# Hyena and pooling block on eight cores: last u projection tapped row by row, filter network moved to directly behind the norm

## Chip, cores and metric

One Trainium2 chip, eight cores; each core computes one of the eight batch elements, and they exchange nothing. The metric is the device time of the slowest core in microseconds.

## The reference, cut to what matters

```
h    = rms_norm(x, g_norm)                                # x: 2048 x 1024 per batch element
proj = h @ w_in + b_in
uc   = centred_short_conv(proj[..., :3072], conv_w, conv_b)     # three taps along the sequence
x0, x1, v = uc[..., :1024], uc[..., 1024:2048], uc[..., 2048:]
k_fwd, k_bwd = implicit_filters(L, ...)                   # three sine layers, one matmul, decay
v    = bidir_long_conv(v * x1, k_fwd, k_bwd, hyena_d)     # by FFT
y_h  = v * x0 * silu(hy_z)
y_p  = multiscale_pool_mixer(pl_in, ...) * silu(pl_z)
x    = x + (gates[0] * (y_h @ w_hyena_out) + gates[1] * (y_p @ w_pool_out)) @ w_out
return rms_norm(x, g_final)
```

## The kernel before, in words

Everything is written by hand: one program per engine, each instruction in the order in which it stands, with semaphores between engines. TensorE (PE) multiplies, ScalarE (ACT) and VectorE (DVE) work element by element, POOL and SP mostly issue DMAs.

The sequence is kept in four phases: row r holds the positions 4m + r, 512 columns of the free axis. The 1024 channels are on partitions, 128 at a time, and are done in four quarters `q` of 256 channels, two blocks `cc` of 128 each. Ahead of the quarters stand the norm of x, its transposes (`transpose_x`, `gain`) and the first two layers of the filter network (`filt(0)` to `filt(3)`); the third layer is `filt(4)` to `filt(7)`, one for each row of 512 positions. A `filt` is a matmul on PE, `filt_arg` on ACT, a range reduction in two instructions on DVE, and `filt_sin` on ACT. `first_words` (ACT) and `net_words` (DVE) then split its result into words of bf16, from which `time_filter` multiplies the filters; `decay` (ACT) gives their factor, `filter_evac` (DVE) takes them out of PSUM, and `negate` (ACT) makes negative copies of half of them.

A quarter runs so. `u_proj(q, cc, w)` is the projection of x1 (w = 0) or v (w = 1), four rows of eight matmuls. ACT brings each row from PSUM to a padded buffer (`u_evac`, line 917), and when all four are there makes the centre tap and the bias for the whole block in one instruction of 2048 columns (`u_center`, line 931). DVE adds the two outer taps in four instructions (`u_conv`, line 1254: two of 1536 columns, two of 512, since a row's neighbour is another row) and multiplies x1 by v (`u_product`, line 1271, four rows). PE transposes the product (`u_transpose`, line 533), ACT copies it out of PSUM (`u_copy`, line 937), and the transform by `cosines` and `sines` can start: it waits for all copies, filters and negations. Beside it PE does `x0_proj` (x0, banks 4 to 7), whose rows ACT evacuates (`x_evac`, line 950) and centres (`x_center`, line 958), and DVE convolves (`x0_conv`, line 1254 again). The sines wait for the first sums of the cosines on DVE (`cos_level1`, lines 1297 and 1298), which stand behind `x0_conv`. After the transforms come butterflies and products on DVE, the pooling branch, the inverse transform, and the next quarter. After quarter 3 the gates and output projections follow.

The order around the change is that of the four loops `for q in range(4)` at lines 689 (PE), 1041 (ACT) and 1370 (DVE), with quarter 0 written apart, since the filter network lies in it. In quarters 1 to 3 ACT does `x_evac`, `x_center`, `u_copy(q, 0)`, `u_copy(q, 1)`:

```
                    x_evac(q, 0, range(4))
                    x_center(q, 0)
                    u_copy(q, 0)
                u_copy(q, 1)
```

POOL loads weights; line 1526 lets it load the pool weights of quarter 0 when all words are split, and after that it clears the pads of x0. SP loads the pool bands once all 16 filters of a quarter are multiplied (line 432).

## Time and profile before

| what | us |
|---|---|
| median of 3 runs (1049.04 to 1051.73) | 1050.9 |
| the profiled execution | 1048.65 |
| its span on the slowest core | 1045.9 |
| spans of the eight cores | 1039.3 to 1045.9 |
| PE busy | 961.1 (92%) |
| DVE busy | 681.2 (65%) |
| ACT busy | 448.3 (43%) |

Times in the trace count from the start of the span on the slowest core. A busy share is a mean over stages with different limits; a seam between stages, where PE waits, is read from the chain of waits and the timeline. The TensorE clock granted by the chip stands in a view of stretches: 1.00 is 2.4 GHz, 0.50 is 1.2 GHz.

### The profile page before, as it was taken

The page shows a single profiled execution, that of the slowest core. Times are in us where ns is not written, and L with a number is a line of the kernel's source. Part 1 is how long each engine was busy: PE and PEld are TensorE (multiplying, and loading weights), DVE is VectorE, ACT ScalarE, POOL GpSimd, SP SyncE. Part 2 cuts the span into 40 slices and gives each one's busy share as a digit, 9 for nine tenths or more (in the row PEclk, how much of TensorE's full clock was granted, in tenths as well). Part 3 has the DMA queues.
Part 4 walks back from the last instruction along what each step waited for, and adds up shares of the span by engine and source line. Part 5 has one row for each costly group of instructions (what it writes and reads, how often), then busy time and mean ns, then how long its engine had stood idle before and what let it go on. Part 6 is the DMA issues. An engine that isn't in the chain of part 4 may idle for free.

```text
span 1045.9 us, 15742 instructions; the slowest of 8 cores (1039.3 to 1045.9 us)
## 1 busy us (share of the span) xinstructions
PE 961.1 (92%) x5600; PEld 543.8 (52%) x5600; DVE 681.2 (65%) x797; ACT 448.3 (43%) x666; POOL 74.2 (7%) x107
## 2 busy tenths in 40 slices
PE   2598899899999999989989998999999999999997
PEld 0443487644468644457764446865434444444343
DVE  2949779996849996876999684999611212122276
ACT  5856733446742444754244574244212121221243
POOL 3100000000000000000000000000000001343200
PEclk9998999999989999989999998999999999999999
DMA  8901311465211176111146621107692307031097
GB/s 270 228 14 21 60 42 41 127 154 138 41 41 45 38 202 152 59 26 61 41 104 172 143 40 40 43 22 200 156 254 67 68 1 161 1 57 25 23 296 245
DMA packets 34084, 102.50 MB, mean 98 GB/s; under 512 B 3731, under 2 KB 5589, under 8 KB 31960
## 3 DMA queue, kind: packets, MB, share of 16 engines
q1 hardware_dynamic: 20526, 77.40, 23.5%
q0 software_dynamic: 12896, 23.60, 14.3%
q8 instruction: 46, 0.75, 0.3%
q10 hardware_dynamic: 586, 0.50, 0.2%
q14 instruction: 30, 0.25, 0.1%
HBM read 109.35 MB, written 15.73 MB: 120 GB/s over the span
## 4 chain that ended last, share of the span: by engine, by line
PE 61%; DVE 21%; issue 9%; ACT 5%; DMA 3%; DVEq 0%; ACTq 0%; POOLq 0%; SPq 0%
PE ps L468 59%; DVE s_AR L1360 3%; DVE s_AR L1329 3%; DMA s_PW<-yps 2%; DVE s_AR L1352 1%; DVE s_AR L1342 1%; DVE s_AR L1340 1%; DVE s_AR L1321 1%; DVE s_AR L1322 1%; ACT s_AR L937 1%; DVE s_AR L1351 1%; DVE s_AR L1319 1%; DVE s_AR L1320 1%; DMA s_AR<-filt_w 1%; PE ps L479 1%
## 5 line engine op out<-in xcount | busy, mean ns | idle before, releaser
L468 PE MATMUL ps<-s_AR 128*128 128x256 bf16 (+1 forms) x2304 | 356.3, 313 | 14.5 <-ACT s_AR L937 7.0
L468 PEld LDWEIGHTS ps<-s_AR 128*128 128x128 bf16 x2304 | 227.3, 99 | 134.9 <-issue 24.0
L468 PE MATMUL ps<-s_HT,s_AR 128*128 128x512 bf16 x1024 | 234.4, 381 | 3.6 <-DVE s_HT L1213 2.6
L468 PE MATMUL ps<-s_HT,s_PW 128*128 128x512 bf16 x768 | 176.1, 382 | 6.8 <-ACT s_PW L1020 6.8
L468 PEld LDWEIGHTS ps<-s_HT,s_AR 128*128 128x128 bf16 x1024 | 100.6, 98 | 127.1 <-issue 8.5
L1254 DVE SCALAR_TENSOR_TENSOR s_AR<-s_AR,s_cw 128x1536 f32<-128x1536 f32 x96 | 118.9, 1280 | 17.6 <-ACT s_AR L931 10.3
L468 PEld LDWEIGHTS ps<-s_HT,s_PW 128*128 128x128 bf16 x768 | 75.3, 98 | 94.4 <-issue 9.4
L1434 DVE TENSOR_TENSOR s_AR<-ps,s_AR 128x512 bf16<-128x512 f32 x32 | 22.1, 692 | 93.7 <-PE ps L468 93.7
L1441 DVE TENSOR_TENSOR s_AR<-ps,s_AR 128x512 f32<-128x512 f32 x32 | 22.1, 692 | 88.4 <-PE ps L468 88.4
L468 PE MATMUL ps<-s_PW,s_AR 128*128 128x512 bf16 x256 | 61.5, 386 | 2.3 <-DMA s_PW<-yps 2.3
L1135 ACT ACTIVATE s_AR<-ps,s_bin 128x512 f32<-128x512 f32 x32 | 22.0, 687 | 88.5 <-PE ps L468 88.5
L468 PE MATMUL ps<-s_PW,s_HT 128*128 128x256 bf16 x512 | 59.2, 273 | 0.0
L1244 DVE TENSOR_TENSOR s_AR<-ps,s_AR 128x512 bf16<-128x512 f32 x64 | 41.0, 689 | 26.4 <-PE ps L468 26.1
L1127 ACT ACTIVATE s_AR<-ps,s_bin 128x512 f32<-128x512 f32 x32 | 21.9, 687 | 83.6 <-PE ps L468 83.6
L917 ACT ACTIVATE s_AR<-ps,s_bin 128x512 f32<-128x512 f32 x64 | 42.2, 683 | 34.6 <-PE ps L468 34.5
L468 PEld LDWEIGHTS ps<-s_PW,s_HT 128*128 128x128 bf16 x512 | 50.1, 98 | 6.6
L998 ACT ACTIVATE s_AR<-ps 128x1024 f32<-128x1024 f32 x16 | 16.4, 1025 | 79.7 <-DVE s_AR L1360 64.7
L468 PEld LDWEIGHTS ps<-s_PW,s_AR 128*128 128x128 bf16 x256 | 25.2, 99 | 33.5 <-issue 4.1
L987 ACT ACTIVATE s_AR<-ps 128x1024 f32<-128x1024 f32 x16 | 16.4, 1024 | 60.9 <-PE ps L468 60.9
L1553 POOL TENSOR_TENSOR s_AR<-s_AR 128x512 bf16<-128x512 f32 x32 | 36.9, 1152 | 73.1 <-DVE s_AR L1441 73.1
L1360 DVE TENSOR_TENSOR s_AR<-s_AR 128x512 bf16<-128x512 f32 x64 | 40.0, 687 | 1.7
L468 PE MATMUL ps<-s_WB,s_HA 128*128 128x512 bf16 x128 | 38.1, 379 | 1.9 <-DVE s_AR L1244 1.9
(118 smaller groups left out, 1022.5 us busy)
## 6 DMA issues: line engine op xcount, KB each, us to landing
s_AR<-ftab SPq DMA_DIRECT2D x32, 512.0 KB, 3.4
s_AR<-itab SPq DMA_DIRECT2D x16, 1024.0 KB, 11.7
s_AR<-x SPq DMA_DIRECT2D x16, 512.0 KB, 17.1
s_PW<-w_in POOLq DMA_DIRECT2D x16, 512.0 KB, 8.9
s_PW<-x SPq DMA_DIRECT2D x16, 512.0 KB, 7.4
out<-s_PW SPq DMA_DIRECT2D x16, 512.0 KB, 4.9
s_AR<-w_in POOLq DMA_DIRECT2D x8, 512.0 KB, 14.2
yhs<-s_AR SPq DMA_DIRECT2D x4, 1024.0 KB, 6.2
```

The source lines that it names most:

```text
L468: last = e.matmul(out, lhsT=l, rhs=r, start=(start and i == 0), stop=(stop and i == len(pairs) - 1))
L917: e.activation(out=prow(pb, r), in_=bank(r), func=AF.Identity, bias=bin_sb[:, chunk:chunk + 1], scale=1.0).then_inc(u_ev, 1)
L987: e.activation(out=X3[:, 0:4, 0:256], in_=ps[:, 1024:2048].rearrange("p (s c) -> p s c", s=4), func=AF.Copy).then_inc(kx_c, 1)
L1127: e.activation(out=tms(n), in_=bank(2 * (n % 4) + 1), func=AF.Sigmoid, bias=bin_sb[:, 56 + n // 4:57 + n // 4], scale=1.0).then_inc(g_sg, 1)
L1135: e.activation(out=tms(n), in_=bank(2 * (n % 4) + 1), func=AF.Sigmoid, bias=bin_sb[:, 48 + n // 4:49 + n // 4], scale=1.0).then_inc(h_sg, 1)
L1244: e.tensor_tensor(out=KU[:, 0:2, ch, :], in0=bank(4 + ch % 4).rearrange("p (s c) -> p s c", s=2), in1=dec(n).unsqueeze(1).to_broadcast([12 ...
L1254: e.scalar_tensor_tensor(out=dst, in0=src, scalar=w, in1=dst, op0=ALU.mult, op1=ALU.add).then_inc(done, 1)
L1329: e.tensor_tensor(out=M3, in0=Z3[:, :, 256:512], in1=Z3[:, :, 0:256], op=ALU.mult).then_inc(pm, 1)
L1360: e.tensor_tensor(out=Yv[:, fc, y0:y0 + 2, :], in0=a, in1=b, op=op).then_inc(ly, 1)
L1434: e.tensor_tensor(out=mg(n // 4)[:, (n % 4) * 512:(n % 4 + 1) * 512], in0=bank(2 * (n % 4)), in1=tms(n), op=ALU.mult).then_inc(g_m1, 1)
L1441: e.tensor_tensor(out=tmt(n), in0=bank(2 * (n % 4)), in1=tms(n), op=ALU.mult).then_inc(h_tp, 1)
L1553: e.tensor_tensor(out=mg(n // 4)[:, ts], in0=tmt(n), in1=mg(n // 4)[:, ts], op=ALU.add).then_inc(h_mg, 1)
```

## The change

Four things are done.

In every quarter the last u projection, `u_proj(q, 1, 1)`, gets a function of its own, `u_last`. ACT evacuates a row and makes the centre tap of that row at once, in instructions of 512 columns; DVE adds the outer taps in eight instructions of 512 columns and multiplies each row as soon as its taps are in, in the order 1, 0, 2, 3 (`LAST`), in which PE transposes and ACT copies them.

In quarters 1 to 3 PE does the first row of `x0_proj`, the transposes of block 0, the other three rows, and the transposes of block 1. ACT does its evacuations and copies in that order, and `x_center` comes behind the last `u_copy`.

In quarter 0 `filt(4)` and `filt(5)` stand directly behind the transposes of x, `filt(6)` and `filt(7)` behind the first row of the first projection; sines and words go ahead of the evacuations.

Also in quarter 0 the first four time filters are multiplied, and evacuated, ahead of the last u projection; filters 4 to 11 stand behind the transposes of block 0, filters 12 to 15 behind those of block 1. ACT's decays are ordered likewise. `x0_proj(0, 0)` waits for the evacuation of these four filters, and filters 4 to 7 for the evacuation of x0.

The counters move with it: `u_cv` counts 20 instead of 16 in a quarter, `u_c0` 7 instead of 4.

```diff
             def u_transpose(q, cc):
...
-                for g in range(4):
-                    n = 4 * (2 * q + cc) + g
+                for i in range(4):
+                    n = 4 * (2 * q + cc) + i
+                    g = LAST[i] if cc else i
...
             for a in range(16):
                 transpose_x(a)
+            filt(4)
+            filt(5)
...
                 if q == 0:
-                    u_proj(0, 0, 0)
-                    filt(4)
-                    filt(5)
-                    u_proj(0, 0, 1)
+                    u_proj(0, 0, 0, range(1))
                     filt(6)
                     filt(7)
+                    u_proj(0, 0, 0, range(1, 4))
+                    u_proj(0, 0, 1)
                     u_proj(0, 1, 0)
+                    for ch in range(4):
+                        time_filter(0, ch)
                     u_proj(0, 1, 1)
-                    x0_proj(0, 0, range(1))
+                    x0_proj(0, 0, range(4))
                     u_transpose(0, 0)
-                    x0_proj(0, 0, range(1, 4))
-                    for ch in range(16):
+                    for ch in range(4, 12):
+                        time_filter(0, ch)
+                    u_transpose(0, 1)
+                    for ch in range(12, 16):
                         time_filter(0, ch)
...
                     u_proj(q, 1, 0)
                     u_proj(q, 1, 1)
-                    x0_proj(q, 0, range(4))
+                    x0_proj(q, 0, range(1))
                     u_transpose(q, 0)
-                u_transpose(q, 1)
+                    x0_proj(q, 0, range(1, 4))
+                    u_transpose(q, 1)
...
+            def u_last(q):
+                g = 2 * q + 1
+                chunk = 16 + g
+                for r in range(4):
+                    e.wait_ge(u_mm, 8 * g + 5 + r)
+                    if r == 0:
+                        e.wait_ge(u_cv, 20 * q + 8)
+                        e.wait_ge(u_c0, 7 * q + 2)
+                        e.wait_ge(u_mul, 4 * g)
+                    e.activation(out=prow(pbv, r), in_=bank(r), func=AF.Identity,
+                                 bias=bin_sb[:, chunk:chunk + 1], scale=1.0).then_inc(u_ev, 1)
+                    e.wait_ge(u_ev, 8 * g + 5 + r)
+                    e.activation(out=av[:, 512 * r:512 * (r + 1)], in_=prow(pbv, r), func=AF.Identity,
+                                 bias=cb_sb[:, chunk:chunk + 1], scale=cw_sb[:, 24 + chunk:25 + chunk]).then_inc(u_c0, 1)
...
                 if q == 0:
-                    u_evac(0, 0, 0)
-                    u_center(0, 0, 0)
-                    filt_arg(4)
-                    filt_arg(5)
-                    u_evac(0, 0, 1, range(1))
                     filt_sin(4)
...
-                    for ch in range(16):
+                    for ch in range(4, 12):
+                        decay(0, ch)
+                    u_copy(0, 1)
+                    for ch in range(12, 16):
                         decay(0, ch)
                     for ch in range(8, 16):
                         negate(0, ch)
...
-                    u_evac(q, 1, 1)
-                    u_center(q, 1, 1)
-                    x_evac(q, 0, range(4))
-                    x_center(q, 0)
+                    u_last(q)
+                    x_evac(q, 0, range(1))
                     u_copy(q, 0)
-                u_copy(q, 1)
-                if q == 0:
-                    x_center(0, 0)
+                    x_evac(q, 0, range(1, 4))
+                    u_copy(q, 1)
+                x_center(q, 0)
...
+            def u_last(q):
...
+                e.wait_ge(u_c0, c + 2)
+                tap(1, prow(pbv, 0), w0)
+                tap(0, prow(pbv, 1), w2)
+                e.wait_ge(u_c0, c + 3)
+                e.wait_ge(u_cv, n + 1)
+                tap(1, prow(pbv, 2), w2)
+                tap(2, prow(pbv, 1), w0)
+                e.wait_ge(u_cv, n + 3)
+                product(1)
+                e.wait_ge(u_cv, n + 2)
+                e.wait_ge(u_c0, c + 4)
+                tap(0, pbv[:, 1538:2050], w0)
+                e.wait_ge(u_cv, n + 4)
+                tap(2, prow(pbv, 3), w2)
+                e.wait_ge(u_cv, n + 5)
+                product(0)
+                tap(3, prow(pbv, 2), w0)
+                e.wait_ge(u_cv, n + 6)
+                product(2)
+                e.wait_ge(u_cv, n + 7)
+                tap(3, pbv[:, 1:513], w2)
+                e.wait_ge(u_cv, n + 8)
+                product(3)
```

ACT, quarter 1, from the evacuations of the last u projection to the transform. Before (line 917 evacuates u, 931 is the centre tap, 950 and 958 the same for x0, 937 copies the transposes, 983 is the first copy of the transform):

```order
L917 ACTIVATE s_AR<-ps,s_bin 128x512 [waits u_mm,u_cv,u_c0]
L917 ACTIVATE s_AR<-ps,s_bin 128x512 [waits u_mm] x3
L931 ACTIVATE s_AR<-s_AR,s_cb,s_cw 128x2048 [waits u_ev,u_mul]
L950 ACTIVATE s_AR<-ps,s_bin 128x512 [waits x_mm,x_pad]
L950 ACTIVATE s_AR<-ps,s_bin 128x512 [waits x_mm] x3
L958 ACTIVATE s_AR<-s_AR,s_cb,s_cw 128x2048 [waits x_ev,k_ev]
L937 ACTIVATE s_AR<-ps 128x4x128 [waits u_tr] x8
L983 ACTIVATE s_AR<-ps 128x512 [waits f_c,u_mul]
```

And now (959 and 962 are `u_last`, 982 and 990 x0, 969 the copies, 1015 the transform), of the four pairs of `u_last` the last:

```order
L959 ACTIVATE s_AR<-ps,s_bin 128x512 [waits u_mm]
L962 ACTIVATE s_AR<-s_AR,s_cb,s_cw 128x512 [waits u_ev]
L982 ACTIVATE s_AR<-ps,s_bin 128x512 [waits x_mm,x_pad]
L969 ACTIVATE s_AR<-ps 128x4x128 [waits u_tr] x4
L982 ACTIVATE s_AR<-ps,s_bin 128x512 [waits x_mm] x3
L969 ACTIVATE s_AR<-ps 128x4x128 [waits u_tr] x4
L990 ACTIVATE s_AR<-s_AR,s_cb,s_cw 128x2048 [waits x_ev,k_ev]
L1015 ACTIVATE s_AR<-ps 128x512 [waits f_c,u_mul]
```

The copies of both blocks now stand ahead of x0's centre tap, and three evacuations of x0 between them.

DVE, quarter 1, from the taps of the last u projection to those of x0. Before (line 1254 taps, 1271 products):

```order
L1254 SCALAR_TENSOR_TENSOR s_AR<-s_AR,s_cw 128x1536 [waits u_c0]
L1254 SCALAR_TENSOR_TENSOR s_AR<-s_AR,s_cw 128x512
L1254 SCALAR_TENSOR_TENSOR s_AR<-s_AR,s_cw 128x1536 [waits u_cv]
L1254 SCALAR_TENSOR_TENSOR s_AR<-s_AR,s_cw 128x512 [waits u_cv]
L1271 TENSOR_TENSOR s_AR<-s_AR 128x512 [waits u_cv]
L1271 TENSOR_TENSOR s_AR<-s_AR 128x512 x3
```

And now (1312 taps, 1317 products):

```order
L1312 SCALAR_TENSOR_TENSOR s_AR<-s_AR,s_cw 128x512 [waits u_c0]
L1312 SCALAR_TENSOR_TENSOR s_AR<-s_AR,s_cw 128x512
L1312 SCALAR_TENSOR_TENSOR s_AR<-s_AR,s_cw 128x512 [waits u_c0,u_cv]
L1312 SCALAR_TENSOR_TENSOR s_AR<-s_AR,s_cw 128x512
L1317 TENSOR_TENSOR s_AR<-s_AR 128x512 [waits u_cv]
L1312 SCALAR_TENSOR_TENSOR s_AR<-s_AR,s_cw 128x512 [waits u_cv,u_c0]
L1312 SCALAR_TENSOR_TENSOR s_AR<-s_AR,s_cw 128x512 [waits u_cv]
L1317 TENSOR_TENSOR s_AR<-s_AR 128x512 [waits u_cv]
L1312 SCALAR_TENSOR_TENSOR s_AR<-s_AR,s_cw 128x512
L1317 TENSOR_TENSOR s_AR<-s_AR 128x512 [waits u_cv]
L1312 SCALAR_TENSOR_TENSOR s_AR<-s_AR,s_cw 128x512 [waits u_cv]
L1317 TENSOR_TENSOR s_AR<-s_AR 128x512 [waits u_cv]
```

Four taps in two sizes have become eight of one, with the products between them.

ACT, quarter 0, from the evacuation of x0 to the transform; before (897 decays, 901 negations):

```order
L950 ACTIVATE s_AR<-ps,s_bin 128x512 [waits x_mm] x3
L897 ACTIVATE s_AR<-s_PD,s_negt 128x256 [waits ld_dlt,x_nd,x_na]
L897 ACTIVATE s_AR<-s_PD,s_negt 128x256 x7
L897 ACTIVATE s_AR<-s_PD,s_negt 128x256 [waits k_ev] x8
L901 ACTIVATE s_AR<-s_AR 128x2x256 [waits k_ev] x8
L937 ACTIVATE s_AR<-ps 128x4x128 [waits u_tr] x4
L958 ACTIVATE s_AR<-s_AR,s_cb,s_cw 128x2048 [waits x_ev,k_ev]
```

And now (912 decays, 916 negations):

```order
L982 ACTIVATE s_AR<-ps,s_bin 128x512 [waits x_mm] x3
L969 ACTIVATE s_AR<-ps 128x4x128 [waits u_tr] x4
L912 ACTIVATE s_AR<-s_PD,s_negt 128x256 x4
L912 ACTIVATE s_AR<-s_PD,s_negt 128x256 [waits k_ev] x4
L969 ACTIVATE s_AR<-ps 128x4x128 [waits u_tr] x4
L912 ACTIVATE s_AR<-s_PD,s_negt 128x256 [waits k_ev] x4
L916 ACTIVATE s_AR<-s_AR 128x2x256 [waits k_ev] x8
L990 ACTIVATE s_AR<-s_AR,s_cb,s_cw 128x2048 [waits x_ev,k_ev]
```

The second block's copies have moved from behind the negations to ahead of the last four decays; the first four decays stand further up.

## Rows read from the trace of the kernel before

**Rows 1.** Head of the page.
```profile
span 1045.9 us, 15742 instructions; the slowest of 8 cores (1039.3 to 1045.9 us)
```

**Rows 2.** Chain that ended last, quarter 1: start us, length us, what ran.
```profile
290.11 1.13 ACT s_AR L937 x2
291.38 4.70 PE ps L468 x24
...
309.50 1.03 ACT s_AR L998
...
372.42 83.05 PE ps L468 x384
```

**Rows 3.** Timeline, seam of quarter 1: start us, length us, engine, line, [idle before <-releaser].
```profile
274.13 1.25 ACT L917 ACTIVATE s_AR<-ps,s_bin 128x512 f32<-128x512 f32 x2
274.33 5.07 DVE L1254 SCALAR_TENSOR_TENSOR s_AR<-s_AR,s_cw 128x1536 f32<-128x1536 f32 x4 [2.29 <-ACT s_AR L931]
...
277.24 7.07 PE L468 MATMUL ps<-s_HT,s_PW 128*128 128x512 bf16 x32
...
280.53 5.07 DVE L1254 SCALAR_TENSOR_TENSOR s_AR<-s_AR,s_cw 128x1536 f32<-128x1536 f32 x4 [1.14 <-ACT s_AR L931]
...
284.15 1.06 PE L533 MATMUL ps<-s_ident,s_AR 128*128 128x128 bf16 x16
284.41 0.69 ACT L950 ACTIVATE s_AR<-ps,s_bin 128x512 f32<-128x512 f32 x1 [1.04 <-PE ps L468]
285.25 2.09 ACT L958 ACTIVATE s_AR<-s_AR,s_cb,s_cw 128x2048 f32<-128x2048 f32 x1
285.70 2.50 DVE L1271 TENSOR_TENSOR s_AR<-s_AR 128x512 bf16<-128x512 f32 x4
287.25 3.99 ACT L937 ACTIVATE s_AR<-ps 128x512 bf16<-128x512 bf16 x8
...
287.97 2.05 PE L533 MATMUL ps<-s_ident,s_AR 128*128 128x128 bf16 x16 [2.77 <-ACT s_AR L937]
```

**Rows 4.** Stretches, core 1: us, PE busy (count), granted clock, DMA share, GB/s.
```profile
107.00:109.00 2.00, 0.14 (x1) 1.00 0.00 0
109.00:112.00 3.00, 3.00 (x15) 1.00 0.00 0
...
289.00:295.00 6.00, 4.63 (x27) 0.50 0.00 0
```

**Rows 5.** Groups by line and form, 60 to 120 us: busy us, mean ns.
```profile
L1254 DVE SCALAR_TENSOR_TENSOR s_AR<-s_AR,s_cw 128x1536 f32<-128x1536 f32 x8 | 14.5, 1814 | 0.4
...
L1254 DVE SCALAR_TENSOR_TENSOR s_AR<-s_AR,s_cw 128x512 f32<-128x512 f32 x8 | 6.0, 744 | 0.0
...
L820 ACT ACTIVATE s_PW<-ps,s_fbf 128x512 f32<-128x512 f32 x4 | 2.9, 762 | 0.0
...
L827 ACT ACTIVATE s_PW<-s_PW 128x512 f32<-128x512 f32 x4 | 2.5, 626 | 1.2 <-DVE s_PW L1163 1.2
```

**Rows 6.** Timeline, quarter 0, and the negations of quarter 1.
```profile
56.33 8.78 PE L468 MATMUL ps<-s_HT,s_AR 128*128 128x512 bf16 x32 [2.56 <-DVE s_HT L1213]
...
70.27 1.28 ACT L827 ACT_TABLE_LOAD   x1 [0.23 <-DVE s_PW L1163]
...
71.25 5.06 DVE L1254 SCALAR_TENSOR_TENSOR s_AR<-s_AR,s_cw 128x1536 f32<-128x1536 f32 x4
...
83.10 5.06 DVE L1254 SCALAR_TENSOR_TENSOR s_AR<-s_AR,s_cw 128x1536 f32<-128x1536 f32 x4
...
106.50 7.00 ACT L897 ACTIVATE s_AR<-s_PD,s_negt 128x256 f32<-128x256 f32 x16
108.03 9.65 DVE L1244 TENSOR_TENSOR s_AR<-ps,s_AR 128x512 bf16<-128x512 f32 x16
...
120.60 4.45 PE L468 MATMUL ps<-s_AR 128*128 128x256 bf16 x24 [2.92 <-ACT s_AR L937]
...
261.34 4.25 ACT L901 ACTIVATE s_AR<-s_AR 128x512 bf16<-128x512 bf16 x8
```

More of the change, by code:

```diff
@@ L502, in time_filter, with u_proj @@
                         e.wait_ge(i_yh, 8 * q)
-                if n >= 4:
+                    else:
+                        e.wait_ge(f_arg, 8)
+                if 4 <= n < 8:
+                    e.wait_ge(x_ev, n - 3)
+                elif n >= 4:
                     e.wait_ge(k_ev, n - 3)
-                else:
-                    e.wait_ge(x_ev, n + 1)
                 group(bank(4 + ch % 4), [(HA[:, ts], WB[:, 0:512]), (HA[:, ts], WB[:, 512:1024]),
                                          (HB[:, ts], WB[:, 1024:1536])]).then_inc(k_mm, 1)
-            def u_proj(q, cc, w):
-                for r in range(4):
+            def u_proj(q, cc, w, rs=range(4)):
+                for r in rs:
                     n = 16 * q + 8 * cc + 4 * w + r
@@ L543, in x0_proj @@
                             e.wait_ge(k_ev, 16 * (q + 1))
-                        else:
-                            e.wait_ge(f_arg, 8)
+                    if q == 0 and cc == 0:
+                        e.wait_ge(k_ev, r + 1)
                     if cc == 1:
@@ L932, in u_center @@
                              bias=cb_sb[:, chunk:chunk + 1], scale=cw_sb[:, 24 + chunk:25 + chunk]).then_inc(u_c0, 1)
+            def u_last(q):
[12 more added lines that the diff above has]
+                                 bias=cb_sb[:, chunk:chunk + 1], scale=cw_sb[:, 24 + chunk:25 + chunk]).then_inc(u_c0, 1)
             def u_copy(q, cc):
-                for g in range(4):
-                    e.wait_ge(u_tr, 4 * (2 * q + cc) + g + 1)
+                for i in range(4):
+                    g = LAST[i] if cc else i
+                    e.wait_ge(u_tr, 4 * (2 * q + cc) + i + 1)
                     e.activation(out=KU[:, 2, 4 * g:4 * g + 4, cc * 128:(cc + 1) * 128],
-                                 in_=bank_bf(g)[:, 0:512].rearrange("p (k c) -> p k c", k=4),
+                                 in_=bank_bf(i)[:, 0:512].rearrange("p (k c) -> p k c", k=4),
                                  func=AF.Copy).then_inc(u_cp, 1)
@@ L1271, in u_product, with tap, product @@
                     e.tensor_tensor(out=ut(cc)[:, ts], in0=ax[:, ts], in1=av[:, ts], op=ALU.mult).then_inc(u_mul, 1)
+            def u_last(q):
+                g = 2 * q + 1
+                chunk = 16 + g
+                n, c = 20 * q + 12, 7 * q + 3
+                w0, w2 = (cw_sb[:, k + chunk:k + chunk + 1] for k in (0, 48))
+                row = [av[:, 512 * r:512 * (r + 1)] for r in range(4)]
+                def tap(r, src, w):
+                    e.scalar_tensor_tensor(out=row[r], in0=src, scalar=w, in1=row[r], op0=ALU.mult,
+                                           op1=ALU.add).then_inc(u_cv, 1)
+                def product(r):
+                    ts = slice(r * 512, (r + 1) * 512)
+                    e.tensor_tensor(out=ut(1)[:, ts], in0=ax[:, ts], in1=av[:, ts], op=ALU.mult).then_inc(u_mul, 1)
+                e.wait_ge(u_c0, c + 2)
[21 more added lines that the diff above has]
+                product(3)
             def x0_conv(q, cc):
@@ L1373, in dve_program @@
                     filt(5)
-                    u_conv(0, 0, 0)
                     net_words(0)
@@ L1378, in dve_program @@
                     filt(7)
+                    u_conv(0, 0, 0)
+                    net_words(2)
+                    net_words(3)
                     u_conv(0, 0, 1)
                     u_product(0, 0)
-                    net_words(2)
-                    net_words(3)
+                    for ch in range(4):
+                        filter_evac(0, ch)
                     u_conv(0, 1, 0)
-                    u_conv(0, 1, 1)
-                    u_product(0, 1)
-                    for ch in range(16):
+                    u_last(0)
+                    for ch in range(4, 16):
                         filter_evac(0, ch)
@@ L1396, in dve_program @@
                     u_conv(q, 1, 0)
-                    u_conv(q, 1, 1)
-                    u_product(q, 1)
+                    u_last(q)
                 x0_conv(q, 0)
```

41 lines of the change are left out of this document (23 added, 18 removed).

## The prediction

> **What bounds the kernel now.** I read the head of the page first [rows 1]: the time is that of the slowest of eight equal cores, 1045.9 us where the fastest takes 1039.3. The profiled execution took 1048.65 us, so 2.75 lie around its span; the median of the runs is 1050.9, 2.25 above this execution. Then the chain of waits [rows 2]. In a quarter it goes through TensorE's products, crosses to ScalarE and VectorE, and returns: the cosine transform of quarter 1 starts at 291.38, the sine transform after it is out at 309.50, VectorE's butterflies follow, and from 372.42 TensorE runs 83.05 us on end into the next quarter. A microsecond won before the cosines is thus handed on whole, unless something else is late there.
>
> The timeline of the seam [rows 3] says why TensorE stands still ahead of the cosines. It ends the x0 projection and the first transposes at 285.2 (284.15 + 1.06), then waits 2.77 us. ScalarE meanwhile runs the 2.09 us centre tap of x0 (line 958) and only then the eight copies of line 937, which free the banks and feed the cosines. VectorE ends the last product at 288.20 (285.70 + 2.50). The same 2.77 us wait stands at 459.11 and 630.03: three seams. The third view is the clock [rows 4]. After the seam it is at 0.50, the 1.2 GHz level, from 289 to 295, while an idle stretch of 1.86 us at 107 to 109 left it at 1.00. From 291.38 to 309.50 are 18.1 us for 98 products of 256 columns and 24 of 512; at the full rate of the x0 projection (7.07 for 32 of 512: 0.221 each, 0.1105 for 256) they are 16.1. With 0.14 for a hand-over taken off, the half clock costs **1.9 us a seam**.
>
> **The seams of quarters 1 to 3, part by part.**
> *ScalarE.* The last u projection now takes four evacuations (0.69) and four centre taps of 512 columns. No row shows such a tap from SBUF. A quarter of the 2.09 is 0.52, a lower end; with the full 2.09 each as the upper, absurd one, I take 0.76, the 512-column line 820 that has the same two pointer operands [rows 5]. Each tap waits for its own evacuation (0.15, from 284.41 + 0.69 to 285.25), and neighbours overlap by 0.12 (two evacuations in 1.25). A pair is 1.48, four 5.9: from 274.13 to 280.1, where evacuations and tap ended at 280.44 before. The last evacuation ends at 279.3, so TensorE's first transposes, now behind x0's first row (out at 279.0), wait 0.4 and end at 280.5; x0's other three rows (5.3) end at 285.8. x0's evacuations and the first four copies hide beside them.
> *VectorE.* u_conv(q, 1, 0) ends at 279.40 as before (274.33 + 5.07). The 1.14 us that VectorE then waited for line 931 goes, since rows 0 and 1 are centred by then. Eight taps of 512 columns cost 0.744 alone [rows 5]; four of line 1254, two of each size, take 5.07 where their own times make 5.12 and one wait 0.10, so neighbours overlap by 0.08: 0.665 each, 5.3 for all. Four products cost 2.50, and the last waits 0.10 for the last tap, as line 1271 does at 285.70. Together 8.0 against 7.67 before: the end moves from 288.20 to **287.4**.
> Here a rule speaks against the change. The rows show that two instructions in a row overlap. The Trainium skill, "VectorE: DVE Perf Modes", section on the TRN2 errata, says that a fixed latency stands between instructions, so that many small tiles pay it each. By that reading eight times 0.744, and the end at 288.1; by the rows 287.4. The rows decide.
> *The end.* Product 3 out at 287.4, four transposes 0.4 with the hand-over, one copy 0.6, its hand-over 0.14 (290.11 + 1.13 to 291.38) [rows 2]: cosines at **288.75** in place of 291.38, **2.6 us** a seam. ScalarE's other copies are done by 288.0. The larger part of this is x0's centre tap, now behind the copies; the taps by row give 0.8 of it. What is late next: the centre tap runs 288.6 to 290.7, x0's convolution to 295.8, its two level-one sums (0.63 each, as line 1271) to 297.1; the sines need them, but TensorE's own work from 288.75 lasts 10.8 us, to 299.5. Covered by 2.4 us; if that cover went, each microsecond would come back.
> *Clock.* TensorE's idle time shrinks from 2.77 and another 1.36 (290.02 to 291.38) ahead of the cosines to about 1.0 and 0.85 with four transposes between. That is nearer to the 1.86 that left the clock at 1.00 than to the seam of now. Ends: 0 and 1.9 us a seam. I take two of three seams saved on the slowest core, **3.8 us** in all.
>
> **Quarter 0.** The filter matmuls 4 and 5 go into the 2.56 us in which TensorE waited for the norm [rows 6], so filter 4 is reduced by VectorE at 57.6, right behind the norm, and ScalarE does table load, sines and words first; its load stood at 70.27. Counted in order (sine and word 0.63 each, evacuation 0.69, the argument steps 0.76, load 1.28, own waits): words 1 are out at 63.2, VectorE's words 0 and 1 and the reduction of filters 6 and 7 (6.8 us from 71.25 + 5.06 to 83.10 before) end at 68.2, and ScalarE's first centre tap ends at 72.5. VectorE is then busy without a break. Before, from the first tap to the last product, 71.25 to 108.03, it took 36.8 us. From that go the 6.8 now done ahead; four filter evacuations come (2.4, 9.65 for 16) and 0.4 for the row order. So 32.8, and the last product is out at **105.3** instead of 108.0. But the tail is longer than it looks: filter 8 waits for the fifth evacuation (106.0), TensorE having been idle since filters 4 to 7, which follow x0's evacuations and are out at about 101.5, so filters 8 to 11 run at about half rate (1.3 each, 0.65 at full) to 110.5, the transposes follow, and ScalarE then does in order four copies (2.0), the four decays put behind them (0.44 each) and eight negations (4.25). That ends at 119.0, cosines at **119.1** against 120.60; 117.5 if TensorE keeps full rate, 121.2 if all eight filters are slow. TensorE's idle time before them is longer than the 2.9 of now, so I credit **1.0 us**, with ends -2.5 and +3.
> Moved on queues: POOL's load of the pool weights waits for all words and goes out some 13 us earlier; SyncE's band load follows filter 15, some 2 us earlier. Neither is waited for until well after the cosines, and nothing but small pad clears is queued behind the first.
>
> **The sum.** 3 x 2.6 + 3.8 + 1.0 = 12.6, so 1048.65 goes to 1036.05, and with the 2.25 by which the median stands above the profiled execution, **1038 us**.
>
> **Rivals.**
> A. *The clock still falls at every seam.* For: 0.85 and 1.0 us of idle time lie close together, four transposes are little work, and of eight cores the unluckiest counts. Against: 1.86 left it up. The gain is then 7.8 + 1.0: **1042**. The Trainium skill, "TensorE: Matmul & The Clock Gate", section on HAM oscillation, says that short bursts between waits send the clock back down; no row here shows a seam of just this shape. Chance 0.25.
> B. *The rows save nothing at the seam, because something else holds the cosines or sines:* the copies behind x0's evacuations, or x0's late convolution. The 2.4 us cover and the copies done by 288.0 speak against it. If the cover went and the gain were eaten, **1048** (1046 to 1050). Chance 0.10.
> C. *Slower: the row-wise taps are dear.* Place: the twelve instructions on VectorE, several with waits on two semaphores. They decide once they take over 10.7 us, 0.89 each: product 3 is then out past 290.1 and the cosines start later than now. At 1.0 each, 12 us, every seam loses 1.3 and quarter 0 2.5 (4 later, less the 1.5): **1057**. For: each wait on the instruction just before costs 0.10 and the overlap. Against: most waits are on the one before that, and no row shows more than 0.11. Chance 0.06.
> D. *The change doesn't do what it says*: the transposes can't use early rows, since TensorE is in x0 until 285.8, and quarter 0 loses 2.5. The moved centre tap alone still gives about 2: **1045**. Chance 0.06.
> The forecast keeps 0.53.
>
> **How the numbers follow.** The likeliest case is 1038. The range takes in both ends of the clock, 1034 with all three seams saved and 1042 with none, and of quarter 0, 2 us lower and 3.5 higher: **1031 to 1046**. A measurement can tell about 0.3%, 3.2 us, from no change. Faster by more: the forecast, A, D and a little of B, 0.86. Within it: most of B, 0.08. Slower: C, 0.06.
>
> **What would show it.** Right: the last row product of a seam some 0.8 us earlier against the start of the projection ahead of it, no centre tap ahead of the copies, cosines 2.6 us earlier, and 128x256 products at 0.11 us from their first one. In quarter 0 the last product at about 105 and ScalarE in an unbroken run of copies, decays and negations up to the cosines. Wrong: a clock of 0.50 after the seams (A); a VectorE stretch over 10 us for the twelve (C); sines released by level one instead of by TensorE (B); the first cosines later than 120.6 (quarter 0's sign).

## The result and the profile after

The changed kernel takes 1036.1 us (median of 4 runs, 1035.6 to 1036.7), the kernel before 1050.3 beside it (4 runs, 1049.0 to 1051.7): 0.9868 of the time, 95% interval 0.9853 to 0.9883, so 14.2 us faster. Forecast were 1038 and 12.9 less than the 1050.9 of then. In all comparisons here the ratios leave out executions in which one half of the chip was disturbed and the medians don't, so differences between kernels below are taken from the ratios. The profiled execution took 1036.63; its slowest core is core 5, where before it was core 1. Head of the page after, to be held against [rows 1]:

```profile
span 1034.3 us, 15810 instructions; the slowest of 8 cores (1026.4 to 1034.3 us)
...
PE 954.6 (92%) x5600; PEld 539.1 (52%) x5600; DVE 682.7 (66%) x813; ACT 450.9 (44%) x678; POOL 74.2 (7%) x107
```

The span falls by 11.6 us; VectorE and ScalarE are busy for 1.5 and 2.6 us more than before and TensorE for 6.5 less, although its products are the same. Of these 6.5, 3.8 lie between the start of the cosines and the first output of the sines in quarters 1 to 3 (53.95 us in all before, 50.19 after), where TensorE is never idle: that is the clock, at half rate for less of the time. The rest lies in other stretches and isn't explained here.

Timeline of the seam of quarter 1 in the changed kernel, core 5, first TensorE, then ScalarE, then VectorE (start us, length us, engine, line, operation, [idle before <-releaser]); [rows 3] is the same seam before:

```profile
278.62 1.05 PE L539 MATMUL ps<-s_ident,s_AR 128*128 128x128 bf16 x16 [0.37 <-ACT s_AR L959]
279.51 5.34 PE L470 MATMUL ps<-s_HT,s_PW 128*128 128x512 bf16 x24
284.69 0.91 PE L539 MATMUL ps<-s_ident,s_AR 128*128 128x128 bf16 x12
286.67 0.38 PE L539 MATMUL ps<-s_ident,s_AR 128*128 128x128 bf16 x4 [1.07 <-ACT s_AR L969]
287.89 4.37 PE L470 MATMUL ps<-s_AR 128*128 128x256 bf16 x24 [0.84 <-ACT s_AR L969]
...
271.25 2.10 ACT L946 ACTIVATE s_AR<-s_AR,s_cb,s_cw 128x2048 f32<-128x2048 f32 x1 [0.85 <-DVE s_AR L1301]
273.25 0.67 ACT L959 ACTIVATE s_AR<-ps,s_bin 128x512 f32<-128x512 f32 x1
274.02 0.81 ACT L962 ACTIVATE s_AR<-s_AR,s_cb,s_cw 128x512 f32<-128x512 f32 x1
...
278.46 0.82 ACT L962 ACTIVATE s_AR<-s_AR,s_cb,s_cw 128x512 f32<-128x512 f32 x1
...
285.54 2.21 ACT L969 ACTIVATE s_AR<-ps 128x512 bf16<-128x512 bf16 x4
287.64 2.08 ACT L990 ACTIVATE s_AR<-s_AR,s_cb,s_cw 128x2048 f32<-128x2048 f32 x1
...
273.45 5.07 DVE L1284 SCALAR_TENSOR_TENSOR s_AR<-s_AR,s_cw 128x1536 f32<-128x1536 f32 x4 [2.29 <-ACT s_AR L946]
278.44 2.73 DVE L1312 SCALAR_TENSOR_TENSOR s_AR<-s_AR,s_cw 128x512 f32<-128x512 f32 x4
281.09 0.68 DVE L1317 TENSOR_TENSOR s_AR<-s_AR 128x512 bf16<-128x512 f32 x1
...
285.73 0.69 DVE L1317 TENSOR_TENSOR s_AR<-s_AR 128x512 bf16<-128x512 f32 x1
```

Three things are to be seen. VectorE goes from the block before (line 1284) into the row taps (line 1312) without the 1.14 us wait of before. x0's centre tap (line 990, 2.08 us) stands behind the last copies. And TensorE's 2.77 us of idle time ahead of its transposes is gone; 1.07 and 0.84 are left around the last four. (The row at 286.67 names ScalarE as what ended the 1.07. The transposes there wait for the copies of block 0, out by 281.81, and for the last product, which ends at 286.42, so it was VectorE.)

To compare kernels whose quarters begin at other times, I read the seam by one distance: from the start of the centre tap of x1's second block, the third of 2048 columns in a quarter (271.25 above; the expectations below call it the second), to the start of the cosines (287.89). It is 16.64 us here; before it was 19.25. On all 24 seams of a run (three seams, eight cores) it repeats within 0.02 us in both kernels.

The clock stands in a view of stretches (us, busy time and count of PE, PEld, DVE, ACT, POOL, granted clock, DMA share, GB/s; PEld is TensorE's weight load), core 5, seams of quarters 1 and 2; the sines' first output of quarter 3 (line 998 before, 1030 after) is below it from ScalarE's timelines, first before, core 1, then after, core 5:

```profile
288.00:292.00 4.00, 4.00 (x24) 2.90 (x23) 2.17 (x2) 2.32 (x2) 0.00 (x0) 0.60 0.00 0
456.00:460.00 4.00, 3.92 (x36) 3.54 (x37) 1.98 (x2) 2.41 (x2) 0.00 (x0) 1.00 0.00 0
```
```profile
651.21 1.02 ACT L998 ACTIVATE s_AR<-ps 128x1024 f32<-128x1024 f32 x1 [3.77 <-PE ps L468]
```
```profile
638.89 1.02 ACT L1030 ACTIVATE s_AR<-ps 128x1024 f32<-128x1024 f32 x1 [3.77 <-PE ps L470]
```

The same 24 products of 256 columns took 4.37 us behind the first seam and 2.78 behind the second (456.08). Read on all cores, the clock fell to 0.50 at 8 of the 24 seams, one on each core (at quarter 1 on cores 1, 3 and 5, at quarter 2 on the other five), where before it fell at all 24. At 638.89 instead of 651.21 the transforms of the last quarter are 12.3 us earlier; the 0.7 that the span loses again lie behind it.

Quarter 0 after, core 5, VectorE, TensorE and ScalarE, against [rows 6]:

```profile
104.69 0.69 DVE L1317 TENSOR_TENSOR s_AR<-s_AR 128x512 bf16<-128x512 f32 x1
...
106.13 0.59 PE L470 MATMUL ps<-s_WB,s_HA 128*128 128x512 bf16 x2 [4.42 <-DVE s_AR L1274]
...
107.96 1.06 PE L470 MATMUL ps<-s_WB,s_HA 128*128 128x512 bf16 x2
...
110.40 1.06 PE L539 MATMUL ps<-s_ident,s_AR 128*128 128x128 bf16 x16
...
119.02 5.16 PE L470 MATMUL ps<-s_AR 128*128 128x256 bf16 x24 [4.97 <-ACT s_AR L916]
...
110.88 2.06 ACT L969 ACTIVATE s_AR<-ps 128x512 bf16<-128x512 bf16 x4 [5.23 <-PE ps L539]
112.81 1.71 ACT L912 ACTIVATE s_AR<-s_PD,s_negt 128x256 f32<-128x256 f32 x4
114.41 4.26 ACT L916 ACTIVATE s_AR<-s_AR 128x512 bf16<-128x512 bf16 x8
```

Filter 8 starts behind 4.42 us of idle time and still runs at full rate (0.59 for its first two products), filters 10 and 11 at half (1.06 for the same two); copies, decays and negations follow in a row until 118.67, and the cosines start at 119.02.

### The profile page after: what moved, and what is told of

Read it like the earlier page. It is cut to its first block, busy times and chain, and to the rows that moved or that the text cites. A ratio compares the mean times of both kernels' runs of the same rounds, so it can differ in the third digit from the quotient of the medians.

```text
span 1034.3 us, 15810 instructions; the slowest of 8 cores (1026.4 to 1034.3 us)
## 1 busy us (share of the span) xinstructions
PE 954.6 (92%) x5600; PEld 539.1 (52%) x5600; DVE 682.7 (66%) x813; ACT 450.9 (44%) x678; POOL 74.2 (7%) x107
## 4 chain that ended last, share of the span: by engine, by line
PE 55%; DVE 24%; issue 11%; ACT 6%; DMA 3%; DVEq 0%; ACTq 0%; POOLq 0%; SPq 0%
PE ps L470 53%; DVE s_AR L1399 3%; DVE s_AR L1430 3%; DMA s_PW<-yps 2%; DVE s_AR L1284 2%; DVE s_AR L1422 1%; DVE s_AR L1391 1%; DVE s_AR L1412 1%; DVE s_AR L1392 1%; DVE s_AR L1410 1%; DVE s_AR L1274 1%; DVE s_AR L1421 1%; DVE s_AR L1389 1%; DVE s_AR L1390 1%; ACT s_AR L959 1%
## 5 line engine op out<-in xcount | busy, mean ns | idle before, releaser
L1284 DVE SCALAR_TENSOR_TENSOR s_AR<-s_AR,s_cw 128x1536 f32<-128x1536 f32 x80 | 99.1, 1280 | 28.4 <-ACT s_AR L990 15.1
L1165 ACT ACTIVATE s_AR<-ps,s_bin 128x512 f32<-128x512 f32 x32 | 22.0, 688 | 88.5 <-PE ps L470 88.5
L1157 ACT ACTIVATE s_AR<-ps,s_bin 128x512 f32<-128x512 f32 x32 | 21.9, 687 | 84.4 <-PE ps L470 84.4
L932 ACT ACTIVATE s_AR<-ps,s_bin 128x512 f32<-128x512 f32 x48 | 31.4, 682 | 19.5 <-PE ps L470 19.4
```

Of the source, the lines that this page charges most:

```text
L932: e.activation(out=prow(pb, r), in_=bank(r), func=AF.Identity, bias=bin_sb[:, chunk:chunk + 1], scale=1.0).then_inc(u_ev, 1)
L1157: e.activation(out=tms(n), in_=bank(2 * (n % 4) + 1), func=AF.Sigmoid, bias=bin_sb[:, 56 + n // 4:57 + n // 4], scale=1.0).then_inc(g_sg, 1)
L1165: e.activation(out=tms(n), in_=bank(2 * (n % 4) + 1), func=AF.Sigmoid, bias=bin_sb[:, 48 + n // 4:49 + n // 4], scale=1.0).then_inc(h_sg, 1)
L1284: e.scalar_tensor_tensor(out=dst, in0=src, scalar=w, in1=dst, op0=ALU.mult, op1=ALU.add).then_inc(done, 1)
```

## Experiments

Two words on reading them. "Offset" is the distance above, from that centre tap to the cosines. "Falls" counts, of the 24 seams of quarters 1 to 3 in the profiled execution, those behind which the first 24 products took visibly longer than 2.62 us to the row that follows them (3.9 to 5.1, against 2.61 or 2.62). Experiments 1 to 3 and the first run of experiment 9 were on a chip on which the kernel before took 1065.5 us; totals are read as ratios to it. Its records show a granted clock of 0.81 inside stretches in which TensorE is never idle, as here on core 5 in experiment 3, which the chips of the other runs don't show; where the seams are those of the changed kernel (experiment 9), their offset is 16.64 there too.

```profile
384.00:394.00 10.00, 10.00 (x40) 4.16 (x39) 8.75 (x9) 5.16 (x8) 0.00 (x0) 0.81 0.85 158
```

**1. The centre tap alone.** The kernel before with one move in quarters 1 to 3:

```diff
                     x_evac(q, 0, range(4))
-                    x_center(q, 0)
                     u_copy(q, 0)
                 u_copy(q, 1)
-                if q == 0:
-                    x_center(0, 0)
+                x_center(q, 0)
```

> The kernel before with one edit: in quarters 1 to 3 ScalarE's copy with scale of x0's first layer (the centre tap, 1.9 to 2.1 us) stands behind both groups of transposed copies instead of ahead of them. Main theory (of the 2.6 us that each of these seams gained, most is this operation leaving ScalarE's path, and the rows give the rest): the cosines start 18.0 +- 0.7 us behind the second centre tap of u instead of before at 19.25, that is 1.2 to 1.9 us earlier a seam, the clock still falls to 0.50 at all or nearly all three seams, and the time is about 1045 us against 1050.3 (1043 to 1047). Rival, the rows carry the seam: VectorE's products end where they did, the cosines move by under 0.4 us a seam, 1049 to 1050.3. Rival, the clock carries it: the time moves only if granted-clock 1.00 appears at seams, by 1.7 us for each.

Measured 1059.4 against 1065.5, ratio 0.9936 (0.9918 to 0.9955). Offset 17.54 to 17.84, falls 24 of 24. Time, offset and falls are as forecast. So the move alone is worth 1.4 to 1.7 us a seam, and nothing of the clock. Three seams make 4.2 to 5.1 of the 6.8 us that the ratio gives; where the rest lies wasn't tested. Core 5, seam of quarter 1, ScalarE and VectorE:

```profile
286.92 0.69 ACT L950 ACTIVATE s_AR<-ps,s_bin 128x512 f32<-128x512 f32 x1 [1.06 <-PE ps L468]
287.50 4.57 ACT L937 ACTIVATE s_AR<-ps 128x512 bf16<-128x512 bf16 x8
...
288.20 2.50 DVE L1269 TENSOR_TENSOR s_AR<-s_AR 128x512 bf16<-128x512 f32 x4
```

The copies now begin right behind x0's last evacuation, and the last product ends at 290.70, 1.5 before the cosines at 292.21: this seam is bound by the products and by the copies together.

**2. The order without the rows.** The changed kernel with whole-block centre tap, taps and products in quarters 1 to 3:

```diff
-                    u_last(q)
+                    u_evac(q, 1, 1)
+                    u_center(q, 1, 1)
                     x_evac(q, 0, range(1))
...
-                    u_last(q)
+                    u_conv(q, 1, 1)
+                    u_product(q, 1)
...
```

(The transposes and copies of block 1 go back to the order 0, 1, 2, 3, and the counters go with them.)

> The changed kernel with whole-block centre tap, taps and products of the last u projection in quarters 1 to 3 (as before); its order and quarter 0 kept. Main theory: u's last product comes 0.7 to 0.9 us later, the cosines 0.6 to 0.9 us later than in the changed kernel at each seam (17.2 to 17.6 us behind the second centre tap of u instead of 16.64), TensorE's idle ahead of the last transposes grows by as much, and the clock falls at all three seams instead of one of three: 3 x 0.8 + 2 x 1.7 = 5.8, so 1041 us (1038.5 to 1042.5; the low end if the clock holds as often as in the changed kernel). Rival, the rows carry the seam: cosines 1.5 to 2.6 us later at each, 1044 or more. Rival, the rows give nothing beside the order: 1036 to 1037.

Measured 1059.8, ratio 0.9955 (0.9937 to 0.9973). Offset 17.54 to 18.13, falls 24 of 24. This was worse than forecast: the cosines are 0.9 to 1.5 us later than with rows, not 0.6 to 0.9, and the gain is half of the 9 us expected. Core 5, quarter 2, TensorE and VectorE show the wait:

```profile
459.14 0.38 PE L547 MATMUL ps<-s_ident,s_AR 128*128 128x128 bf16 x4 [1.73 <-DVE s_AR L1310]
...
458.19 2.50 DVE L1310 TENSOR_TENSOR s_AR<-s_AR 128x512 bf16<-128x512 f32 x4
```

TensorE has x0 done and waits for the products of the whole block. Splitting x0's products without making the rows early doesn't help; it is no better than experiment 1.

**3. The rows without the order.** The changed kernel with x0's four products, its evacuations and its centre tap where they were before:

```diff
                     u_last(q)
-                    x_evac(q, 0, range(1))
+                    x_evac(q, 0, range(4))
+                    x_center(q, 0)
                     u_copy(q, 0)
-                    x_evac(q, 0, range(1, 4))
                     u_copy(q, 1)
...
```

(The centre tap behind the copies stays in quarter 0 alone, and TensorE does all four rows of x0 ahead of the first transposes.)

> The changed kernel with its rows, but TensorE's and ScalarE's order of before in quarters 1 to 3: x0's four products and evacuations in one piece, x0's centre tap ahead of the transposed copies. Quarter 0 as changed. Main theory: ScalarE's path (four evacuations, x0's centre tap of 2 us, eight copies) holds the cosines where they were, 18.9 to 19.4 us behind the second centre tap of u (before 19.25, changed 16.64), although the last product comes 0.8 us earlier; the clock falls at all three seams; about 1049 us, quarter 0's 0.9 us less than before (1047 to 1050). Rival, the rows carry the seam: 1040 or less. Rival, rows and order share it evenly: 1043 to 1045.

Measured 1065.7, ratio 0.9995 (0.9982 to 1.0008); offset 19.24 to 19.39, falls 24 of 24. The rows alone give nothing at a seam. Quarter 0 stands in its new order here; the microsecond expected of it doesn't show in the ratio, whose interval reaches 1.9 us below the kernel before. Core 0, quarter 1, ScalarE and TensorE:

```profile
284.12 0.69 ACT L981 ACTIVATE s_AR<-ps,s_bin 128x512 f32<-128x512 f32 x1 [1.04 <-PE ps L470]
284.96 2.09 ACT L989 ACTIVATE s_AR<-s_AR,s_cb,s_cw 128x2048 f32<-128x2048 f32 x1
286.96 3.98 ACT L968 ACTIVATE s_AR<-ps 128x512 bf16<-128x512 bf16 x8
...
287.68 2.04 PE L539 MATMUL ps<-s_ident,s_AR 128*128 128x128 bf16 x16 [2.76 <-ACT s_AR L968]
```

This is the picture of [rows 3] with finished products waiting. ScalarE's centre tap holds TensorE for 2.76 us.

**4. Rows and centre tap, x0 in one piece.** As the changed kernel, but all four rows of x0 ahead of the first transposes:

```diff
-                    x0_proj(q, 0, range(1))
+                    x0_proj(q, 0, range(4))
                     u_transpose(q, 0)
-                    x0_proj(q, 0, range(1, 4))
                     u_transpose(q, 1)
```

(ScalarE's evacuations likewise.)

> The changed kernel with one part of its order undone in quarters 1 to 3: TensorE makes all four rows of x0's first layer ahead of u's first group of transposes and ScalarE takes them out ahead of its first copies, as before; the rows of the last u projection and x0's centre tap behind the copies stay. It tells where the 1.0 us went that the rows gave only together with the order. Main theory (x0's products keep TensorE until 12.0 us behind the second centre tap of u, and all eight copies, 4.4 us, stand behind the last of them): cosines at 17.3 to 17.6 us instead of 16.64, as with the centre tap's move alone, and the time 2.5 to 6 us above the changed kernel's 0.9864 of the time before, by how often the clock falls, 0.989 to 0.992. Rival, the rows need only the centre tap's move: 16.6 to 16.8, and 0.986 to 0.988.

Measured 1035.7 on another chip, ratio 0.9898 (0.9881 to 0.9916); offset 17.02, falls 14 of 24. The time is as expected, the offset isn't: 17.02, not 17.3 to 17.6. I had priced the copies at the 4.4 us that they took in experiment 1, where they waited for products. With the products early they take 4.0, in a row behind the last evacuation; core 1, quarter 1:

```profile
282.50 0.69 ACT L981 ACTIVATE s_AR<-ps,s_bin 128x512 f32<-128x512 f32 x1 [1.04 <-PE ps L470]
283.09 4.01 ACT L968 ACTIVATE s_AR<-ps 128x512 bf16<-128x512 bf16 x8
```

The seam in one table, from the timelines of all cores:

| centre tap moved | rows | x0 split | offset us | falls |
|---|---|---|---|---|
| no (before) | no | no | 19.25 | 24 |
| no (3) | yes | no | 19.24 to 19.39 | 24 |
| yes (1) | no | no | 17.54 to 17.84 | 24 |
| yes (2) | no | yes | 17.54 to 18.13 | 24 |
| yes (4) | yes | no | 17.02 | 14 |
| yes (after) | yes | yes | 16.64 | 8 |

**5. The changed kernel again**, beside 6 to 8:

> The changed kernel, unaltered, on the chip of the runs beside it, which are read against it. Main theory: the cosines start 16.64 us behind the second centre tap of u at all three seams of all cores; the granted clock is at 0.50 in 8 to 13 of these 24 seams and at 1.00 in the others; 0.987 of the time before, 1036 us where the kernel before takes 1050 (1051 where it takes 1065). Rival, the gain hangs on the chip: above 0.991 of the time before.

Measured 1033.5 against 1047.4, ratio 0.9864 (0.9846 to 0.9882). Offset 16.64 at all 24 seams, falls 8, one on each core.

**6. TensorE's idle time filled.** Products that nobody uses, in the seam (`fill(q, n)` multiplies n products of x0's first row once more, into a bank that is written anew later):

```diff
-                    u_transpose(q, 1)
+                    u_transpose(q, 1, range(3))
+                    fill(q, 4)
+                    u_transpose(q, 1, range(3, 4))
+                    fill(q, 3)
```

> The changed kernel with seven more matmuls of 512 columns in TensorE's idle of each seam of quarters 1 to 3 (four behind the last but one group of transposes, three behind the last); their results land in a bank that is written anew and are not used. Main theory (the clock falls at the seam because TensorE stands idle there, and a fall costs 1.67 us): all seams at 1.00, cosines at their place of 16.6 to 16.9, so 1.7 to 2 us less than the changed kernel on the same chip, about 1034.4 against 1036.1. Rival, the clock falls at a seam for another reason: it falls in 8 to 13 of 24 seams as before and the time is the same or 0.3 to 1 us longer from the added matmuls. Rival, the added work draws the clock down elsewhere: seams at 1.00 and the time the same.

Measured 1032.2, ratio 0.9849 (0.9826 to 0.9872). Offset 16.64 as before, falls 0 of 24. The difference to experiment 5 is 1.6 us (0.0015 of 1047.4), near the 1.7 to 2 expected; the intervals of the two ratios overlap, so the time alone wouldn't settle it, and the profiled execution ends no earlier (mean span of the cores 1028.8 against 1028.7). The records show where the gain is: from the cosines of quarter 0 to those of quarter 3 the mean of the cores is 502.0 us instead of 503.5, while the cosines of quarter 0 came 0.9 later and the end behind quarter 3 took 0.7 longer. Core 2, quarter 1, TensorE, the filling at 286.79 and 288.25, and behind it 2.78 for the 24 products:

```profile
286.79 1.03 PE L470 MATMUL ps<-s_HT,s_PW 128*128 128x512 bf16 x4
288.03 0.38 PE L539 MATMUL ps<-s_ident,s_AR 128*128 128x128 bf16 x4 [0.21 <-ACT s_AR L976]
288.25 0.81 PE L470 MATMUL ps<-s_HT,s_PW 128*128 128x512 bf16 x3
289.25 2.78 PE L470 MATMUL ps<-s_AR 128*128 128x256 bf16 x24 [0.19 <-ACT s_AR L976]
```

**7. Quarter 0's last transposes earlier** on TensorE:

```diff
-                    for ch in range(4, 12):
+                    for ch in range(4, 8):
                         time_filter(0, ch)
                     u_transpose(0, 1)
-                    for ch in range(12, 16):
+                    for ch in range(8, 16):
```

> The changed kernel with the second group of u's transposes of quarter 0 ahead of time filters 8 to 15 on TensorE instead of behind 11. Main theory (quarter 0's cosines wait for ScalarE's eight decays and copies, which stand behind these transposes, and a part of the wait is the order): the cosines of quarter 0 start at about 115.3 to 117 us instead of 119.0, and the time is 2 to 4 us less than the changed kernel on the same chip. Rival, filter evacuations or decays hold the cosines anyway: cosines at 118.5 to 119.5, time within 0.7 us of the changed kernel.

Measured 1029.6, ratio 0.9821 (0.9803 to 0.9838), 4.5 us less than experiment 5 (0.0043 of 1047.4), a little over the 2 to 4 forecast. The cosines of quarter 0 start at 112.4 to 115.7 us, 114.3 in the mean of the cores (experiment 5: 118.4; forecast 115.3 to 117), and behind them the clock is at 0.50 on 2 cores instead of all 8; falls in quarters 1 to 3 are 6 of 24. So the change had left 4 us lying in quarter 0, by its own order.

**8. Useful work in the seam.** Experiment 7's kernel, and the first row of the z projection moved:

```diff
-                    u_transpose(q, 1)
+                    u_transpose(q, 1, range(3))
+                    z_proj(q, 0, range(1))
+                    u_transpose(q, 1, range(3, 4))
                 cosines(q, 0)
-                z_proj(q, 0, range(3))
+                z_proj(q, 0, range(1, 3))
```

(In quarter 0 that row stands behind the last filter, with a wait for its evacuation.)

> The kernel with quarter 0's transposes ahead of filters 8 to 15, and besides the first row of the z projection (eight matmuls of 512 columns, 1.7 us at 1.00, work that is needed later anyway) in TensorE's seam between the last but one and the last group of transposes instead of behind the cosines. Main theory: the clock holds at 1.00 at all 24 seams; the cosines of quarters 1 to 3 start 0.3 to 0.8 us later (16.9 to 17.4), the sines 0.9 to 1.4 us earlier; 3 x 1.1 and 1.7 for the clock, so 4 to 5 us less than with the transposes alone. Rival, VectorE's first level of the cosines is late for the sines, since the row no longer covers it: sines 0 to 0.4 us earlier at a seam, total gain only the clock's 1.7. Rival, the row holds up the last transposes so far that nothing is left: same or slower.

Measured 1020.9 us (1019.7 to 1023.1), ratio 0.9749 (0.9732 to 0.9767): by the ratios 12.0 us below the changed kernel on the same chip, and 26.3 below the kernel before. Offset 17.13, falls 0 of 24 and none in quarter 0. Core 3, quarter 1, TensorE:

```profile
278.57 1.89 PE L470 MATMUL ps<-s_HT,s_PW 128*128 128x512 bf16 x8
280.29 0.39 PE L539 MATMUL ps<-s_ident,s_AR 128*128 128x128 bf16 x4
281.51 2.78 PE L470 MATMUL ps<-s_AR 128*128 128x256 bf16 x24 [0.84 <-ACT s_AR L974]
...
290.43 5.40 PE L470 MATMUL ps<-s_AR 128*128 128x256 bf16 x48
```

The row fits where TensorE stood idle, the cosines come 0.5 later by the offset, and the sines start 8.92 behind them without a wait. From cosines to cosines a quarter takes 165.4 us, where the changed kernel takes 166.6 with the clock up and 168.2 with it down. The gain over experiment 7 is 7.5 (0.0072 of 1047.4), not 4 to 5. I had left out the row moved in quarter 0; with it the cosines of quarter 1 come 0.8 earlier in the mean of the cores. Those of quarter 3 come 3.9 earlier, and from them to the sines the moved row and the clock make another 2.3. The mean span of the cores falls by 6.4, so what the slowest core gained beyond that isn't of the seams: in experiment 7 its two slowest cores had the clock fall once more behind quarter 3, where they waited 2.06 and 2.29 us for a load, and no core had it in experiment 8.

**9. Quarter 0 in its old order**, rows in all quarters: the three loops of quarter 0 as in the kernel before, with `u_last(0)`; the diff is that of the change, reversed. It ran twice, first on the chip of experiments 1 to 3:

> The changed kernel with quarter 0 in the order of before on TensorE, ScalarE and VectorE; rows for the last u projection in all four quarters, and the new order in quarters 1 to 3. Main theory (quarter 0's order is worth 0.9 us, and its rows almost nothing there, since the time filters stand behind them): the sines of quarter 0 end at 138.0 to 138.6 us instead of 137.5, the seams of quarters 1 to 3 are as in the changed kernel, and the time is 1037 us against 1036.1 (1036.3 to 1038). Rival, quarter 0 carries a good part of the gain: 1040 or more. Rival, quarter 0's order is worth nothing or costs: 1036 or less.

Measured 1054.4, ratio 0.9906 (0.9884 to 0.9929). Offset 16.64, falls 13 of 24. The cosines of quarter 0 start at 121.9 in the mean of the cores, 0.9 later than in experiment 1, which has no rows, on the same chip: the rows, expected to be worth almost nothing there, may cost something in the old order. Without the changed kernel on that chip, the total told nothing of quarter 0's order. Hence again, with it beside:

> The changed kernel, unaltered, as the one against which the run beside it is read, on the same chip. All theories: 0.986 to 0.988 of the time before; the cosines of quarter 0 start at 117 to 120.5 us, with the clock at 0.50 behind them on all cores.

> The changed kernel with quarter 0 in the order of before, once more, now with the changed kernel on the same chip. Main theory (quarter 0's new order is worth about 1 us: its cosines start 1.5 to 3 us earlier than in the old order, but the clock then falls on all cores where the old order kept it at 1.00 on some, 1.67 us each): cosines of quarter 0 at 120 to 123 us, and 0.5 to 2 us above the changed kernel. Rival, quarter 0 carries a good part of the gain, as the first run of this kernel on another chip leaves open: 3.5 us or more above the changed kernel. Rival, quarter 0's order is worth nothing: within 0.4 us of it or below.

Measured 1036.1 (ratio 0.9885, 0.9865 to 0.9904) against 1034.7 (0.9869, 0.9849 to 0.9889): 1.7 us above by the ratios. The intervals overlap, so the size is inconclusive, though it agrees with the main theory. In the records the cosines of quarter 0 start at 122.2 in the mean of the cores in the old order and at 118.5 in the new; but in the new, behind 4.97 us of idle time, the clock is at 0.50 after them on all eight cores, and in the old, where the idle time is 2.92 on every core, on four. Cores 0 and 3 in the old order, TensorE:

```profile
122.19 4.45 PE L470 MATMUL ps<-s_AR 128*128 128x256 bf16 x24 [2.92 <-ACT s_AR L959]
```
```profile
123.28 2.78 PE L470 MATMUL ps<-s_AR 128*128 128x256 bf16 x24 [2.92 <-ACT s_AR L959]
```

Falls in quarters 1 to 3 are 8 in both, and the cosines of quarter 3 start 1.9 us later in the old order: quarter 0 doesn't carry a good part of the 14.

## Why the prediction was right, step by step

**The seam.** Forecast 2.6 us, measured 2.61 (19.25 to 16.64). A pair of evacuation and tap took 1.49 (273.25 to 274.74; forecast 1.48), but by errors that cancel: the tap 0.81 where I took 0.76, its wait for the evacuation 0.10 where I took 0.15. VectorE's twelve instructions took 7.98 us, from 278.44 to 286.42 (forecast 8.0); the idle times left are 1.07 and 0.84 (forecast 1.0 and 0.85). From the last product to the cosines it took 1.47 us (286.42 to 287.89); the terms written down, 0.4, 0.6 and 0.14, make 1.14, while 287.4 and 288.75 lie 1.35 apart, so there the forecast is better than its sum. Four taps in 2.73 are 0.68 each, not 0.744. Rival C, at 0.89 or more, is out. The Trainium skill's fixed latency between instructions ("VectorE: DVE Perf Modes", section on the TRN2 errata) is there, since four more instructions cost 0.31 us (7.98 against 7.67), but not at the full 0.744 a piece that the prediction made of it.

**Whose the gain is.** "The larger part of this is x0's centre tap" holds (1.4 to 1.7 of 2.61 alone), but the sentence on the taps by row, "give 0.8 of it", treats the parts as if they added up. They don't: the rows are worth 0 without the move, about 0.6 with it (17.6 to 17.02), and 0.9 to 1.5 where x0 is split besides. The split is worth nothing without the rows, and 0.38 with them. What counts is which chain ends last: ScalarE's before, ScalarE's and VectorE's together once the tap is gone.

**The clock.** Forecast: two of three seams saved, 3.8 us. Measured: 16 of 24, two on each core. From cosines to the sines' output core 5 takes 17.79 at the seam that fell (305.68 less 287.89) and 16.20 at the last two; 18.12 less 16.20 is the 1.9 that I had priced for before [rows 2]. The three seams together make 3.76, 53.95 before less 50.19. Experiment 6 shows that it is TensorE's idle time that costs the clock, since with it filled no seam falls. Rival A would have given falls everywhere. Why it is one seam of three, and not another number, no run here tells; that I took just this share was luck. 6 to 14 seams of 24 fell in the kernels with 1.9 to 2.2 us of idle time there in all, and all 24 in those with more. The section of the Trainium skill that stood beside rival A ("TensorE: Matmul & The Clock Gate", HAM oscillation) tells of a kernel whose clock falls again in every pass of its loop, at a wait for a DMA. The trace agrees in part: the seams here, with waits of 1.07 and 0.84 us, fell at 8 of 24.

**Quarter 0.** The last product ends at 105.38 (forecast 105.3), filters 8 to 11 at 110.6 (110.5), the cosines start at 119.02 (119.1). With the clock fallen behind them, the sines are out at 137.55 instead of 138.41: 0.9 us, credited 1.0. But I had priced the tail and not questioned it: experiment 7 shows that filters 8 to 11 ahead of the transposes cost 4 us.

**The sum.** 12.6 forecast; 12.3 at the sines of quarter 3, 11.6 in the span, 12.0 in the profiled executions. The median fell by 14.2, since the changed kernel's stands 0.5 below its profiled execution, where I had assumed 2.25 above, as in the kernel before. These 2.8 us, against the 0.6 by which the sum was too large, are the 1.9 by which 1038 was off, but for rounding; no step of the sum is. Rival B is out, since the sines waited for nothing but TensorE. Rival D is out, since quarter 0 gained and the early rows were used: without them the cosines are 0.9 to 1.5 later (experiment 2). Its 1045 didn't follow from its parts either: three times 2 less 2.5 is 3.5, which makes 1047.

## What to carry to other kernels

Where two engines' chains end close together, taking from one is worth only the distance to the other; price the parts of a change together, and undo each alone before saying which one did it. In a short wait of TensorE ahead of a dense stretch, look for a product that is due later anyway: here one moved row of 1.7 us took away the half clock at every seam and shortened each by 1.2 us.

## What the runs showed of the hardware that I had not expected

- One unbroken idle time isn't the measure of the clock's fall: in quarter 0 in the old order 2.92 us left it at 1.00 on four of eight cores, while in the seams 1.07 and 0.84 us with four transposes between brought it to 0.50 at one of three.
- The slowest core of the profiled execution, before and after, is one with a fall more. Behind quarter 3 core 5 of the changed kernel waited 3.06 us for a load until 751.12, and the stretch 748 to 756 shows 0.79; the other seven waited 0 to 1.89 us for it and kept 1.00. In the kernel before core 1, the slowest there, waited 2.32 us for that load and fell too.
- One chip granted 0.81 in a stretch without idle time, and there a kernel of 1050 us takes 1065. Neighbouring cores had it together: in experiment 1 the records show 45.5 us of it on cores 0 and 1 each, none on 2 and 3, 76.0 on 4 and 5, 70.6 on 6 and 7.
